# First loads reordered on one queue, wide state rows, and the state update moved to the second FFN quarter of a decoder layer on eight cores

### What is the reference?

```python
a = rmsnorm(h, norm_mix)
u, vg, q, k, vm, o, zi, zf = jnp.split(a @ w_in, SPLITS, axis=-1)
u = jax.nn.gelu(u); vg = layernorm(jax.nn.gelu(vg), gm_ln_g, gm_ln_b)
y_gm = u * (einsum('htj,bnjhd->bnthd', tril(w_s), vh) + b_s)
# mLSTM, one chunk of L tokens: prompt L=128, sample L=8
b = jnp.cumsum(lf, -1); g = b + m[..., None]
D = where(tril, b[..., :, None] - b[..., None, :] + ig[..., None, :], -inf)
m_t = maximum(g, D.max(-1)); w_intra = exp(D - m_t); w_inter = exp(g - m_t)
s = einsum('bhtd,bhsd->bhts', q, k) * w_intra
num = einsum('bhts,bhse->bhte', s, v) + w_inter * einsum('bhtd,bhde->bhte', q, C)
den = s.sum(-1) + w_inter * einsum('bhtd,bhd->bht', q, n)
hm = num / maximum(abs(den), exp(-m_t))
C_new = dec * C + einsum('bhs,bhsd,bhse->bhde', w_end, k, v)
n_new = dec * n + einsum('bhs,bhsd->bhd', w_end, k)
h = h + concat([y_gm, sigmoid(o) * rmsnorm(hm, ml_norm)]) @ w_out
h = h + square(relu(rmsnorm(h, norm_ffn) @ w_up)) @ w_down
h = h + sigmoid(rmsnorm(h, norm_ple) @ w_ple_gate) * (pe @ w_ple_proj)
y = rmsnorm(h, norm_final)
```

### Which lines change?

- At the start, x of the first two groups and the weights of u and v go on the GpSimd queue in the order constants, x of group 0, u, x of group 1, v. The two tiles of x of a prompt group are one transfer of 8 KB rows, from an input that the host lays out so. Before, x went tile by tile on SyncE beside the weights.
- Eight small constant inputs become one block (cpk, 128 x 512) that is loaded first, and one row (rpk); the one-hot block OH is computed on the chip. Later x groups and weights are on the same queue, released by earlier norms than before.
- The state buffers CSB (bf16, read by the sample's mixing) and CSF (f32, updated) hold 128 columns rather than 129, so that a load or store of eight sequences is one row of 1,024 elements per partition; the normalizer column is dealt with apart (NBF, NDEC, and one small matmul per head in the sample's mixing).
- The prompt's last state goes out as one transfer (o_CN) in place of four of C and one of n with 4-byte elements; two other small outputs are stored without a transposing access.
- The state update starts in group 0 of the second FFN quarter, and its first two loads are placed after group 4 of the first.

```diff
-    xp = din("xp", [2048, DM]); xs = din("xs", [128, DM])
+    xp = din("xp", [8, 128, 2048]); xs = din("xs", [128, DM])
...
-    wgate = din("wgate", [128, 8, 8])
-    gains = din("gains", [128, 40]); gbias = din("gbias", [128, 2]); lngb = din("lngb", [1, 1024])
-    gbs = din("gbs", [2, 512]); nfin = din("nfin", [DM])
+    cpk = din("cpk", [128, 512]); rpk = din("rpk", [1, 2048]); nfin = din("nfin", [DM])
     wsT = din("wsT", [2, 128, 4, 128])
-    cident = din("cident", [128, 128]); cmask = din("cmask", [128, 2, 128]); coh = din("coh", [4, 512])
-    cseg = din("cseg", [4, 2, 128]); cseq = din("cseq", [128, 16])
+    cseg = din("cseg", [4, 2, 128])
 
     y_p = dout("y_p", [2048, DM]); y_s = dout("y_s", [128, DM])
-    o_Cp = dout("o_Cp", [4, 128, 128]); o_Np = dout("o_Np", [4, 128]); o_Mp = dout("o_Mp", [1, 4])
+    o_CN = dout("o_CN", [128, 516]); o_Mp = dout("o_Mp", [4, 1])
...
-        CSB = [A.bf(8 * 130, ("p (j e) -> p j e", dict(j=8)))[:, :, 0:129] for _ in range(2)]
+        CSB = [A.bf(8 * 128, ("p (j e) -> p j e", dict(j=8))) for _ in range(2)]
...
-        CSF = [R.f32(8 * 129, ("p (j e) -> p j e", dict(j=8))) for _ in range(3)]
+        CSF = [R.f32(8 * 128, ("p (j e) -> p j e", dict(j=8))) for _ in range(3)]
+        NDEC = R.f32(64, ("p (h j) -> p h j", dict(h=4)))
...
-        def load_x(t, af, eng="sp"):
-            dma(Hs(t), t["x"], eng, after=af)
+        def load_x(grp, af=(), eng="sp"):
+            sl, t = grp[0]["slot"], grp[0]
+            o_ = H_OFF // 4 + sl * DM
+            dma(AR[:, o_:o_ + DM * len(grp)], xs if t["ty"] else xp[t["i"] // 2], eng, after=af)
 
         P.tag = "start"
+        dma(CPK[:], cpk, eng="pool")
+        load_x(GROUPS[0], eng="pool")
+        load_win("u")
         memset("dve", ONEB[:], 1.0)
-        load_x(SEQT[0], ())
-        dma(GN[:], gains)
-        dma(IDF, cident)
-        load_x(SEQT[1], ())
+        memset("dve", BSR, 0.0)
+        memset("dve", ONEF, 1.0)
+        cp("dve", IDB[:], IDF)
         memset("pool", NEGH[:], -0.5)
-        load_win(["u"])
-        cp("dve", IDB[:], IDF)
-        memset("dve", BSR, 0.0)
+        load_x(GROUPS[1], eng="pool")
+        load_win("v")
...
+        memset("dve", WGT, 0.0)
         for v_ in VAUG:
             memset("dve", v_[:, :, 128:129], 1.0)
-
...
+        ts("dve", GN[:, G_MLG:G_MLG + 4], GN[:, G_MLG:G_MLG + 4], 0.5, ALU.mult)
+        ts("dve", GBI[32:64, 1:2], GBI[32:64, 1:2], -1.0, ALU.mult)
+        wgc = CPK[:, 448:512].rearrange("p (k c) -> p k c", k=8)
+        for c_ in (0, 4):
+            cp("dve", WGT[:, :, 8 * c_:8 * c_ + 4], wgc[:, :, c_:c_ + 4])
+        oh = GSM[0][:, 0:4]
+        tt("dve", oh, IDF[:, 0:4], IDF[:, 32:36], ALU.add)
+        tt("dve", oh, oh, IDF[:, 64:68], ALU.add)
+        cp("dve", OH, oh.unsqueeze(2).to_broadcast([128, 4, 128]))
+
+        def row_consts(af):
+            o_ = NUM[0].offset
+            rp = AR[0:1, o_:o_ + 2048]
+            dma(rp, rpk, eng="pool", after=af)
             for i, r_ in enumerate((GROW, BROW)):
-                dma(lr[i], lngb[:, i * 512:(i + 1) * 512], after=af)
                 p = ps("M")
-                mm(p, [(ONEF[0:1, :], lr[i])])
+                mm(p, [(ONEF[0:1, :], rp[:, i * 512:(i + 1) * 512])])
                 cp("act", r_, p)
...
+            r2 = QCSS.rearrange("p h e -> p (h e)")
+            for ty in range(2):
+                r1, b_ = rp[:, 1024 + 512 * ty:1536 + 512 * ty], BSR[:, ty, :]
+                cp("dve", b_[0:1, :], r1)
+                tt("dve", r2[32:33, 0:512], r1, b_[0:1, :], ALU.subtract)
+                cp("dve", b_[32:33, :], r2[32:33, 0:512])
+                tt("dve", b_[64:65, :], r2[32:33, 0:512], b_[32:33, :], ALU.subtract)
+
+        def mix_consts(ty, t0, m01, af, eng):
+            dma(t0, wsT[ty], eng, after=af)
             ts("dve", m01, MSK[:, ty, :], -1.0, ALU.is_ge)
-            tt("dve", WM[:, ty], T1[0], m01.unsqueeze(1).to_broadcast([128, 4, 128]), ALU.mult)
-            b_ = BSR[:, ty, :]
-            cp("dve", b_[0:1, :], r1[0:1, :])
-            tt("dve", r2[32:33, :], r1[0:1, :], b_[0:1, :], ALU.subtract)
-            cp("dve", b_[32:33, :], r2[32:33, :])
-            tt("dve", b_[64:65, :], r2[32:33, :], b_[32:33, :], ALU.subtract)
+            tt("dve", WM[:, ty], t0, m01.unsqueeze(1).to_broadcast([128, 4, 128]), ALU.mult)
...
         def load_csb(h, hf, af):
-            j0 = hf * 8
-            last_c[:] = [dma(CSB[hf][:, :, 0:128], sC[h, :, j0:j0 + 8, :], eng="pool", after=af)]
-            cp("dve", CSB[hf][:, :, 128], NCOL[:, h, j0:j0 + 8])
+            dma(CSB[hf], sC[h, :, hf * 8:hf * 8 + 8, :], eng="pool", after=af)
 
         def sample_prep(af):
             dma(NCOL[:], snT, after=af)
-            dma(SEQ[:], cseq, after=af)
+            cp("dve", NBF[:], NCOL[:])
+            o_ = CSB[0].offset // 2
+            mix_consts(1, AR[:, o_:o_ + 512].rearrange("p (h t) -> p h t", h=4), AR[:, o_ + 512:o_ + 640], af, "sp")
             for hf in range(2):
                 memset("pool", QTD[hf], 0.0)
                 load_csb(0, hf, af)
-            mix_consts(1, af)
...
-                    o_ = mmx([(pq[:, 0:129], qd[:, s, :], csb[:, s, :], hf == 0 and s == 0, hf == 1 and s == 7)
+                    o_ = mmx([(pq[:, 0:128], qd[:, s, :], csb[:, s, :], hf == 0 and s == 0, hf == 1 and s == 7)
                               for s in range(8)])
                     if hf:
                         o_.preds.add(prev.idx)
                     prev = o_
-                act(QCSS[:, h, :], pq[:, 0:129], AF.Copy, scale=wint[:, h:h + 1])
+                act(QCSS[:, h, 0:128], pq[:, 0:128], AF.Copy, scale=wint[:, h:h + 1])
+            pq = ps("M")
+            mmx([(pq[:, h * 16:(h + 1) * 16], qt[:, h, 0:128], NBF[:, h, :], True, True) for h in range(4)])
+            dn = small(8, 36, 4)
+            own = QTD[0].rearrange("p j t -> p (j t)")[:, 0:128].bitcast(F32).rearrange("p (h j) -> p h j", h=4)
+            tt("dve", own, pq[:, 0:64].rearrange("p (h j) -> p h j", h=4), SEQ.unsqueeze(1).to_broadcast([128, 4, 16]), ALU.mult)
+            P.add("dve", [("tensor_reduce", dict(out=dn, in_=own, axis=AX.X, op=ALU.add))], [own], [dn], vcost("dve", 64))
+            tt("dve", QCSS[:, :, 128], dn, wint, ALU.mult)
...
-                        for h in range(4):
-                            dma(o_Cp[h], CST[:, h, 0:128])
-                        dma(o_Np.rearrange("h d -> d h"), CST[:, :, 128], allow_slow_non_contiguous=True)
-                        dma(o_Mp.rearrange("a h -> h a"), MPREV[:, 0:1], allow_slow_non_contiguous=True)
+                        dma(o_CN, CST.rearrange("p h e -> p (h e)"))
+                        dma(o_Mp, MPREV[:, 0:1])
...
-            cp("dve", csf[:, :, 128], NCOL[:, h, j0:j0 + 8])
+            if c == 0:
+                tt("dve", NDEC, NCOL[:], DECB[:], ALU.mult)
             for grp3 in ((0, 1, 2), (3, 4, 5), (6, 7)):
                 bj = ps("X")
                 mmx([(bj[:, k3 * 129:(k3 + 1) * 129], KMK[:, jj, :], VWS[:, h, 0:129], True, True)
                      for k3, jj in enumerate(grp3)])
                 for k3, jj in enumerate(grp3):
                     stt("dve", csf[:, jj, :], csf[:, jj, :], DECB[:, h, j0 + jj:j0 + jj + 1],
-                        bj[:, k3 * 129:(k3 + 1) * 129], ALU.mult, ALU.add)
-            dma(o_Cs[h, :, j0:j0 + 8, :], csf[:, :, 0:128])
-            cp("dve", NOUT[:, h, j0:j0 + 8], csf[:, :, 128])
+                        bj[:, k3 * 129:k3 * 129 + 128], ALU.mult, ALU.add)
+                n3, ja = len(grp3), j0 + grp3[0]
+                tt("dve", NOUT[:, h, ja:ja + n3], NDEC[:, h, ja:ja + n3], bj[:, 128:129 * n3:129], ALU.add)
+            dma(o_Cs[h, :, j0:j0 + 8, :], csf)
             if c == 7:
                 dma(o_NsT, NOUT)
 
         def state_load(c):
             h, half = c // 2, c % 2
-            dma(CSF[c % 3][:, :, 0:128], sC[h, :, half * 8:half * 8 + 8, :])
+            dma(CSF[c % 3], sC[h, :, half * 8:half * 8 + 8, :])
...
-            if 0 < gi:
-                for t in grp:
-                    load_x(t, nops[gi - 1][:1] if gi < 4 else ())
+            if gi == 4:
+                load_x(grp, nops[3])
+            elif gi > 4:
+                load_x(grp)
             P.tag = f"N{gi}"
             nops[gi] = stage_N(gi)
             if gi == 0:
-                load_win("v", after=nops[0][:1])
-                consts_a(nops[0][1:])
-                wgc = BIG[0].rearrange("p h t -> p (h t)")[:, 0:64].rearrange("p (k c) -> p k c", k=8)
-                dma(wgc, wgate, after=nops[0][1:])
-                memset("pool", WGT, 0.0)
-                for c_ in (0, 4):
-                    cp("dve", WGT[:, :, 8 * c_:8 * c_ + 4], wgc[:, :, c_:c_ + 4])
-                consts_b(nops[0][1:])
-                mix_consts(0, nops[0][1:])
+                row_consts(nops[0][:1])
+                mix_consts(0, BIG[0], BIG[1][:, 0, :], nops[0][:1], "pool")
+                load_x(GROUPS[2], nops[0][:1], "pool")
```

(131 more changed lines are left out.)

### What does the profiler show before the change?

One profiled execution on the slowest core, in us unless ns is written; L12 is line 12 of the kernel. 1 busy time (PEld: TensorE's weight loads), 2 busy tenths in 40 slices (PEclk: granted clock), 3 DMA queues, 4 the chain that ended last, 5 costly groups with the idle time before them and its releaser, 6 DMA issues.

```text
span 976.7 us, 17447 instructions; the slowest of 8 cores (964.8 to 976.7 us)
## 1 busy us (share of the span) xinstructions
PE 895.5 (92%) x5987; PEld 537.0 (55%) x5987; DVE 565.2 (58%) x1057; ACT 400.0 (41%) x742; POOL 257.1 (26%) x347
## 2 busy tenths in 40 slices
PE   4989999969999984399999999999999999999995
PEld 1668566657667653255556555655556555455552
DVE  1576987727775881355646555444444456667565
ACT  2586556636556562154212111221122245446453
POOL 2374564435534562011101001000000011223222
PEclk9999999989999998699999999999999999999998
DMA  9597033085000579920109601181000601111112
GB/s 182 140 170 106 22 130 100 33 97 66 3 1 2 98 138 186 117 89 2 33 11 167 136 23 49 34 149 25 1 1 8 128 12 44 55 55 55 49 59 93
DMA packets 50099, 70.04 MB, mean 72 GB/s; under 512 B 11592, under 2 KB 31948, under 8 KB 49244
## 3 DMA queue, kind: packets, MB, share of 16 engines
q0 software_dynamic: 19856, 29.89, 20.5%
q1 hardware_dynamic: 30156, 39.04, 14.0%
HBM read 80.68 MB, written 18.12 MB: 101 GB/s over the span
## 4 chain that ended last, share of the span: by engine, by line
PE 79%; DMA 8%; DVE 6%; issue 3%; ACT 2%; POOL 1%; SPq 1%; DVEq 0%; POOLq 0%; ACTq 0%
PE pb L252 79%; DMA AR<-sC 6%; DVE AR L252 5%; ACT AR L252 2%; DMA AR<-cident 1%; POOL SMALL L252 1%; SPq L276 1%; DMA AR<-gbs 1%; DVE SMALL L252 0%; POOL AR L252 0%; DVE MPREV L252 0%; ACT L252 0%; DVEq L235 0%; POOLq L283 0%; ACTq L235 0%
## 5 line engine op out<-in xcount | busy, mean ns | idle before, releaser
L252 PE MATMUL pb<-AR 128*128 128x256 bf16 (+4 forms) x5235 | 847.6, 321 | 50.6 <-DVE AR L252 39.3
L252 PEld LDWEIGHTS pb<-AR 128*128 128x128 bf16 x5235 | 488.0, 99 | 383.6 <-issue 63.4
L252 ACT ACTIVATE AR<-pb 128x384 f32<-128x384 f32 (+6 forms) x376 | 178.4, 489 | 437.3 <-PE pb L252 328.4
L252 DVE TENSOR_TENSOR AR<-AR,pb 128x512 f32<-128x512 f32 (+1 forms) x202 | 128.7, 644 | 147.6 <-PE pb L252 146.0
L252 DVE TENSOR_TENSOR AR<-AR 128x384 bf16<-128x384 f32 (+7 forms) x254 | 138.2, 544 | 98.9 <-ACT AR L252 95.8
L252 ACT ACTIVATE AR<-AR 128x1024 bf16<-128x1024 f32 (+4 forms) x120 | 99.5, 835 | 82.9 <-DVE AR L252 33.0
L252 POOL TENSOR_TENSOR AR<-AR 128x512 f32<-128x512 f32 (+3 forms) x85 | 100.3, 1195 | 62.7 <-DVE AR L252 37.2
L252 POOL TENSOR_SCALAR SMALL<-SMALL 128x1 f32<-128x1 f32 x85 | 24.9, 293 | 244.5 <-ACT AR L252 222.8
L252 ACT ACTIVATE AR<-AR,SMALL 128x1024 bf16<-128x1024 f32 (+1 forms) x68 | 72.0, 1060 | 33.8 <-POOL SMALL L252 22.9
L252 POOL TENSOR_TENSOR SMALL<-SMALL,NEGH 128x1 f32<-128x1 f32 (+1 forms) x102 | 72.9, 717 | 39.8 <-DVE SMALL L252 28.5
L252 DVE TENSOR_TENSOR AR<-pb,GN 128x1024 bf16<-128x1024 bf16 x51 | 61.9, 1218 | 31.2 <-PE pb L252 31.1
(11 more groups left out here) (56 smaller groups left out, 213.5 us busy)
## 6 DMA issues: line engine op xcount, KB each, us to landing
AR<-xp SPq DMA_DIRECT2D x16, 512.0 KB, 5.2
AR<-w_up POOLq DMA_DIRECT2D x4, 2048.0 KB, 17.8
AR<-w_down POOLq DMA_DIRECT2D x4, 2048.0 KB, 28.3
y_p<-AR SPq DMA_DIRECT2D x16, 512.0 KB, 2.6
hscr<-AR SPq DMA_DIRECT2D x8, 512.0 KB, 3.2
AR<-hscr SPq DMA_DIRECT2D x8, 512.0 KB, 25.5
AR<-sC SPq DMA_DIRECT2D x8, 512.0 KB, 4.2
o_Cs<-AR SPq DMA_DIRECT2D x8, 512.0 KB, 5.5
```

Source lines behind the costliest of these rows:

```text
L252: ins = getattr(e, name)(**kw)
```

### What were the times without the change?

| what | value |
|---|---|
| time, median of 3 runs | 981.67 us (980.19 to 982.17) |
| time of the profiled execution | 978.26 us |
| its span on the slowest core | 976.7 us |
| spans of the eight cores | 964.8 to 976.7 us |
| TensorE busy | 895.5 us, 92% of the span |
| VectorE, ScalarE, GpSimd busy | 565.2, 400.0, 257.1 us |
| HBM read and written | 80.68 MB and 18.12 MB |
| DMA packets under 512 B | 11,592 of 50,099 |
| share of the chain that ended last: TensorE, DMA | 79%, 8% |

### Did it help?

Change in run time: -3.3%.

The changed kernel takes 948.77 us (median, 945.88 to 951.21) against 980.93 us for the kernel before, taken on the same chip: a ratio of 0.9674, 95% interval 0.9639 to 0.9708. The profiled execution took 947.8 us; its span is 946.0 us on the slowest core, which is now core 6, where it was core 2 before. The eight spans went from a mean of 970.7 us to 941.7 us, 29.0 us less; core 2 alone went from 976.7 to 937.6 us, 39.1 us less.

The account below looks back on a forecast made before the run. After the mixing layer TensorE was taken to bound the kernel, idle only where a late transfer holds VectorE. Gains of 28 + 2 + 5 + 6 = 41 us led from 981.67 to about 941 us, 8 times in 10 between 929 and 958.

Parts of the forecast that it names:

- The change takes the update out of this stretch, which removes the hole: -28 us.: First FFN quarter: moving the state update out removes TensorE's 28.08 us idle behind VectorE's wait for a state load; -28 us.
- About -2 us more for matmuls at the lower rate: First FFN quarter: the 16 matmuls after the hole took 4.59 us against 2.76 us before it; about -2 us.
- -5 us: Sample's mixing: most of the 6.63 us state-load wait goes, less about 1 us for normalizer matmuls and small vector operations.
- -6 us: Kernel start: x ahead of the u weights starts real TensorE work some 10 us earlier, then it waits for v.
- The stated way to a slower kernel: Second FFN quarter: state loads meet weights, about 40 us shows on TensorE, about 985 us; slower by over 0.2%: chance 0.04.

### Why was the prediction right in its time and wrong in its largest step?

The forecast was 941 us, 929 to 958, and the kernel took 948.77 us. That the time came out in the range is in good part luck: the largest term came in for a reason that the forecast did not have.

- **"The change takes the update out of this stretch, which removes the hole: -28 us."** This was the largest term: TensorE's idle time in the first FFN quarter, 28.08 us on the slowest core, in which VectorE's state update waited for a state load. The hole did go, but this step failed. The first chunk of the state update did not move: VectorE still does it between 366.89 and 376.3 us, and with the update written back in its old place the changed kernel took 948.23 us, the same. I read the place in the program as the time of execution, though a planner sets the order of the work.
- **What removed the hole, the main cause of the gain**, is that the transfers which the first FFN quarter needs come in time. TensorE's idle time there fell from 22.6 to 1.4 us in the mean of the eight cores, 21.2 of the 29.0 us by which the mean span fell. Two things made the transfers late, and both had to go. First, small pieces in the SyncE queue, which takes turns packet by packet with the weights (2,222 and 2,230 packets in the same 35 us): state rows of 512 B, four stores of C in 512 B pieces, and one of n in 4 B pieces. With all of these made wide in the kernel before it took 966.11 against 978.84 us, 12.7 us less. Second, the weights themselves: the load of the second quarter's w_up stood 2 us ahead of the first quarter's w_down in the GpSimd queue, and 15 us ahead after the change. With that one issue moved back, and every other instruction in its order, the changed kernel took 957.56 us, 8.8 us more, and TensorE waited 15.6 us in the mean for w_down.
- **The parts hide each other**, so that none shows its worth alone. The one wide prompt store alone gave the kernel before nothing that can be measured (ratio 0.9986, 0.9969 to 1.0004), yet putting the narrow prompt stores back cost the changed kernel 16 us. Wide state rows alone gave the kernel before 8.4 us, and with the wide prompt store 12.7; these two intervals overlap (0.9839 to 0.9934, 0.9838 to 0.9899), so it is not shown that the store adds anything there. Narrow state rows alone cost the changed kernel about 3 us, inside the noise, and beside the narrow prompt stores nothing more. With the prompt's stores narrow or the w_up load late in the changed kernel, or with one or both of the wide transfers in the kernel before, TensorE still stood idle 12.6 to 20.8 us in the mean.
- **The size, 28 us, was that of one core.** The hole was 17.8 to 28.1 us long, by core, 21.8 in the mean, and the forecast took the profiled slowest core. That core 2 did gain 39.1 us, close to the 41 that the forecast's gains add up to. But the time is that of the slowest of eight: after the change another core is last, and from slowest to slowest the span fell by 30.7 us (976.7 to 946.0).
- **"About -2 us more for matmuls at the lower rate"** fits: 16 matmuls of 384 columns took 4.59 us after the hole, and 2.76 us before it and in the changed kernel. From 390 to 410 us of the kernel before (core 2), when TensorE had stood idle since 378.1 us and began again at 406.18, the granted clock was 0.50, the lower of its two levels (1.2 GHz); in the changed kernel TensorE is busy 19.95 us of that stretch, at 1.00 (2.4 GHz).
- **"-5 us" for the sample's mixing**, whose state loads became one row per partition. The wait of 6.63 us for a state load is gone from the trace, and the new matmuls take 0.25 us. No run isolates it.
- **"-6 us" for the start**, with x ahead of the weights. Real work on TensorE began 8.0 us earlier in the mean (24.5 against 32.5 us). With the sample's part that should have put the FFN some 13 us earlier. It started 6.35 us earlier; the rest was lost at the end of the mixing, in a wait of 4.29 us for VectorE on all eight cores and in matmuls at a lower granted clock behind it (0.66 from 335 to 340 us on core 1). With the second w_up issue moved back that wait goes, the clock there is 1.00, and the FFN does start 12.8 us earlier.
- **The stated way to a slower kernel**, that the state loads meet the next weights in the second quarter, did not come: TensorE was busy 79.62 of the 80 us from 480 to 560 us on the slowest core.

What stays open: how much of the earlier w_up issue comes from the earlier start, and how much from the new order of the mixing, both of which the planner worked out from the changed inputs.

### What carries over to other kernels?

Where two DMA queues run at once, count packets and not bytes: the queue with the small pieces gets the small share, and even a store of 2 KB in 4 B pieces, whose own result nobody waits for, can cost 7 us through the loads behind it. When a wait is taken away, look for the transfer that would have been late next, since a change that is right can gain little until its partner is made too. Where a planner orders the work, read from the trace when the moved work runs before putting a price on the move, and size a hole on all cores, not on the slowest one alone.

### What did the runs show that was not expected?

One VectorE instruction of 4 partitions by 256 elements took 0.42 us in the kernel before, 5.67 us in the changed one, and 1.24 us with the second w_up issue moved back, with nearly the same length on each of the cores. The timeline of VectorE on core 1, before, after, and with the issue moved back:

```profile
343.78 0.42 DVE L252 TENSOR_TENSOR AR<-AR 4x256 bf16<-4x256 f32 x1
```

```profile
329.90 5.67 DVE L252 TENSOR_TENSOR AR<-AR 4x256 bf16<-4x256 f32 x1
```

```profile
330.00 1.24 DVE L252 TENSOR_TENSOR AR<-AR 4x256 bf16<-4x256 f32 x1
```

In the changed kernel GpSimd had waited 7.7 us in front of the w_up issue, and its five next instructions then ran back to back (timeline of GpSimd, core 0):

```profile
328.31 0.97 POOL L276 DMA_DIRECT2D AR<-w_up  x1 [7.72 <-PE pb L252]
329.31 2.04 POOL L252 TENSOR_TENSOR AR<-CPK,AR 128x512 f32<-128x512 f32 x2
331.31 3.05 POOL L252 TENSOR_TENSOR AR<-AR 128x516 bf16<-128x516 bf16 x3
```

On that core the VectorE instruction began at 328.96, while GpSimd was still at the issue, and ended at 334.63 us, 0.27 us after GpSimd's run of five (331.31 + 3.05 = 334.36). With the issue moved back GpSimd runs the same five back to back (core 1):

```profile
329.93 2.22 POOL L252 TENSOR_TENSOR AR<-CPK,AR 128x512 f32<-128x512 f32 x2 [8.30 <-DVE AR L252]
332.11 3.05 POOL L252 TENSOR_TENSOR AR<-AR 128x516 bf16<-128x516 bf16 x3
```

There VectorE's instruction, begun at 330.00 us, was done at 331.24, after the first of the five (ended at 330.97) and before the other four were. So the run of five alone does not hold it for 5.67 us. The Trainium skill, "SBUF — State Buffer", section "SBUF: two separate sides", describes a port pair that VectorE and GpSimd share by an exclusive lock: whichever starts first has it for a whole instruction. The run with the issue moved back fits that, as GpSimd had begun 0.07 us earlier; the changed kernel does not fit it plainly, as VectorE's instruction began 0.35 us ahead of the first of the five and was held through all of them. What differs is the weight issue right in front, and no run here shows whether that is the cause.

Each core's TensorE waited 4.29 us for that VectorE instruction. So the early w_up issue does more than the 8.8 us that it shows: it took away a wait of 15.6 us for w_down, and the FFN starts 6.4 us later with it.
